# Order of the gate and up products of a mixture-of-experts stage: upper parts of two weight tiles, then their lower parts

**Profiler page.** The page is one execution under the profiler, slowest core; times in us unless marked ns, Lnnn a source line. Parts: engine busy times, 40 slices in busy tenths (PEclk is TensorE's granted clock), DMA queues, the critical chain, the costliest instruction groups (busy, mean ns, idle before and its releaser), DMA issues.

```text
span 2702.1 us, 46433 instructions
## 1 busy us (share of the span) xinstructions
PE 2634.7 (98%) x18206; PEld 2248.2 (83%) x18206; DVE 2009.3 (74%) x1902; ACT 1472.6 (54%) x1448; POOL 90.6 (3%) x82
## 2 busy tenths in 40 slices
PE   8999999999999999999999998999999999999998
PEld 7889898888889888888889897778787878787776
DVE  6666866666666966676667756888888888888887
ACT  5444514445444414455446625677667767776765
POOL 6000006000000000000000000000000000000000
PEclk9999999999999999999999998999999999999999
DMA  8554314555564305555565407999999999999993
GB/s 282 191 187 163 116 34 141 188 193 175 190 201 133 102 32 172 188 197 172 186 186 144 155 3 258 342 345 339 344 343 343 349 341 338 354 341 343 328 352 115
DMA packets 342896, 601.51 MB, mean 223 GB/s; under 512 B 11984, under 2 KB 180816, under 8 KB 342608
## 3 DMA queue, kind: packets, MB, share of 16 engines
q1 hardware_dynamic: 335264, 590.85, 63.1%
q10 hardware_dynamic: 7472, 8.35, 0.9%
HBM read 598.11 MB, written 1.05 MB: 222 GB/s over the span
## 4 chain that ended last, share of the span: by engine, by line
PE 59%; DMA 25%; DVE 8%; ACT 3%; DVEq 2%; issue 1%; ACTq 0%; PEldq 0%; another core or an unknown queue 0%; SPq 0%; PEld 0%
PE ps L2917 13%; DMA raw<-in_ffn_w_down 12%; PE ps L2946 7%; PE ps L2921 6%; PE ps L566 6%; DMA raw<-in_w_in 6%; DVE wlo L315 4%; PE ps L590 4%; PE ps L2951 3%; PE ps L569 3%; DMA work<-in_moe_w_gate 2%; PE ps L855 2%; ACT whi L311 2%; DVEq L317 1%; DMA raw<-in_dn_w_out 1%
## 5 line engine op out<-in xcount | busy, mean ns | idle before, releaser
L315 DVE TENSOR_TENSOR wlo<-raw,whi 128x2048 fp32r<-128x2048 f32 (+1 forms) x394 | 901.6, 2288 | 210.2 <-ACT whi L311 201.4
L311 ACT CAST whi<-raw 128x2048 fp32r<-128x2048 f32 (+1 forms) x394 | 751.5, 1909 | 402.6 <-DMA raw<-in_ffn_w_down 142.7
L2917 PE MATMUL ps<-whi,xboth 128*128 128x512 f32 x1792 | 459.3, 398 | 5.4 <-issue 2.1
L566 PE MATMUL ps<-xboth,whi 128*128 128x512 f32 x1680 | 420.8, 392 | 0.0
L2917 PEld LDWEIGHTS ps<-whi,xboth 128*128 128x128 f32 x1792 | 330.0, 188 | 81.0 <-issue 14.7
L566 PEld LDWEIGHTS ps<-xboth,whi 128*128 128x128 f32 x1680 | 305.3, 189 | 57.2
L315 DVE TENSOR_TENSOR wlo<-U,whi 128x2048 fp32r<-128x2048 f32 x112 | 256.4, 2289 | 53.2 <-ACT whi L311 50.3
L311 ACT CAST whi<-U 128x2048 fp32r<-128x2048 f32 x112 | 214.1, 1912 | 81.3 <-DMA U<-in_moe_w_up 72.4
L569 PEld LDWEIGHTS ps<-xboth,wlo 128*128 128x128 f32 x1680 | 229.2, 190 | 16.4
L2921 PE MATMUL ps<-wlo,xboth 128*128 128x512 f32 x896 | 240.0, 390 | 0.4 <-DVE wlo L315 0.4
L569 PE MATMUL ps<-xboth,wlo 128*128 128x256 f32 x1680 | 234.2, 282 | 0.0
(11 more groups left out here) (545 smaller groups left out, 3604.9 us busy)
## 6 DMA issues: line engine op xcount, KB each, us to landing
raw<-in_moe_w_gate SPq DMA_DIRECT2D x58, 1024.0 KB, 5.6
raw<-in_moe_w_up SPq DMA_DIRECT2D x56, 1024.0 KB, 6.0
U<-in_moe_w_up SPq DMA_DIRECT2D x56, 1024.0 KB, 5.8
U<-in_moe_w_down SPq DMA_DIRECT2D x56, 1024.0 KB, 5.6
raw<-in_ffn_w_gate SPq DMA_DIRECT2D x55, 1024.0 KB, 5.3
raw<-in_ffn_w_up SPq DMA_DIRECT2D x55, 1024.0 KB, 5.2
raw<-in_ffn_w_down SPq DMA_DIRECT2D x55, 1024.0 KB, 4.8
work<-in_moe_w_gate SPq DMA_DIRECT2D x54, 1024.0 KB, 6.0
```

The lines of the kernel that those rows point to most:

```text
L311: act.copy(whi[:, n % SPLIT, 0:width], buf[:, 0:width]).then_inc(hi_ready[n % RAW], 1)
L315: dve.tensor_tensor(wlo[:, n % SPLIT, 0:width], buf[:, 0:width], whi[:, n % SPLIT, 0:width], ALU.subtract).then_inc(split_ready[n % SPLIT], 1)
L566: pe.matmul(ps[:, first_bank + b, :], whi[:, n % SPLIT, c * GW + b * P:c * GW + (b + 1) * P], xboth[:, c].rearrange("p a t -> p (a t)"), s ...
L2917: pe.matmul(dst, part[:, k * C // 2 + c, xhalf(q)], whi[:, (m + k) % SPLIT, c * EW:(c + 1) * EW], start=(k == 0 and c == 0 and part is xhi ...
```

**Old kernel.**

| | before |
|---|---|
| median of 3 runs | 2703.74 us (2702.92 to 2706.0) |
| profiled execution, its own time | 2703.99 us |
| its span in the trace | 2702.1 us |
| TensorE busy, weight loads busy | 2634.7 us (98%), 2248.2 us (83%) |
| VectorE, ScalarE busy | 2009.3 us (74%), 1472.6 us (54%) |
| granted TensorE clock, mean | 0.991 |
| first and last start of a gate or up product (L2917) | 1661.0 and 2673.5 us |
| L2917 (upper parts), L2921 (lower parts): matmuls | 1792, 896 |
| L2946 (down products, upper parts): matmuls | 448 on each part of the hidden group |

**Task.**

```python
def swiglu_2(x, w_gate, w_up, w_down):
    return (jax.nn.silu(x @ w_gate) * (x @ w_up)) @ w_down

def moe_ffn(h, router_w, router_b, w_gate, w_up, w_down):
    ...
    for e in range(N_EXPERTS):          # 8 experts, 1024 -> 3584 -> 1024
        y = swiglu_2(t, w_gate[e], w_up[e], w_down[e]).astype(jnp.float32)
        out = out + gates[:, e:e + 1] * y
    return out.astype(h.dtype).reshape(b, s, d)
```

**Modification.** In `by_token` the single loop over the two tiles `k` of a pair becomes two loops: the first runs the upper products of both tiles, the second the lower products of both. Before, the order was upper 0, lower 0, upper 1, lower 1; it becomes upper 0, upper 1, lower 0, lower 1. `by_token` serves gate and up; the down products are not changed. The two releases `tile_done` stay with the last lower product of their tile.

```diff
                         for part in (xhi, xlo):
                             pe.matmul(dst, part[:, k * C // 2 + c, xhalf(q)], whi[:, (m + k) % SPLIT, c * EW:(c + 1) * EW],
                                       start=(k == 0 and c == 0 and part is xhi), stop=False)
+                for k in range(2):
                     lower(m + k)
                     for c in range(C // 2):
                         mm = pe.matmul(dst, xhi[:, k * C // 2 + c, xhalf(q)], wlo[:, (m + k) % SPLIT, c * EW:(c + 1) * EW],
```

**After the run.** The kernel now needs 3.1% more time.

The kernel with the change took 2788.70 us (median of 4 executions, 2782.81 to 2792.25) against 2703.33 us before: 1.0311 times the time before, 95% interval 1.0299 to 1.0324, or 85 us more. The profiled execution took 2782.81 us with a span of 2781.0 us, so the two traces differ by 78.9 us. Up to the expert stage they run alike: the first gate product starts at 1660.3 us, and at 1661.0 before.

What follows compares the result with a forecast made beforehand. The prediction took TensorE in the expert stage to be bounded by a loop through ScalarE and VectorE; 55 delays of 1.1 us, with small terms either way, summed to 60 us, 2764 us. It forecast 2762 us, range 2735 to 2785.

Steps and rivals of the forecast that it cites:

- The late cast pushes the chain back by 1.1 us in 55 groups, 60 us: Expert stage, gate to down products: ScalarE's later cast delays Silu through hidden part by 1.1 us, 55 groups, 60 us.
- a VectorE addition ahead of the second subtraction, which may add some: Two groups of an item, on VectorE before the second subtraction: may lengthen the delay; no size given.
- the sum: Expert stage: 60 us of delay in all, the addition unsized and some 5 us of relief against it, giving 2764 us.
- The 0.46 us of idleness shows that the chain ends last, so a delay counts in full: Before the down products: idleness occurring 42 times, 20.3 us in 900 us, means any delay there counts fully.
- the loop through ScalarE and VectorE: Expert stage: TensorE is bounded by a loop running through ScalarE and VectorE and back to its down products.
- The up pair has room: Up products, reordered too: their casts lie behind the gate's chain, with room, so no time was added.
- Slower groups relieve the transfers, some 5 us: Late in the expert stage: slower groups ease the transfers, a gain of some 5 us against the delay.
- The other side, transfers as the limit: Before the down products: transfers set the pace, delay hidden, time stays at 2703 us; chance within 0.2% was 0.04.

**Why the prediction was right in direction and too small.**

The main cause of the measured 85 us is a wait of TensorE: 68.3 of the 78.9 us by which the profiled executions before and after differ. With both tiles' lower products at the end, the first gate tile is released only 0.9 us before the second. ScalarE's cast for that release, 1.91 us long, is then still running when the gate is done; Silu, the next cast, a subtraction and the lower part of the hidden group all follow it in order, and TensorE's down products wait for the last of them. That wait grew from 3.1 to 71.4 us on the matmuls' row (from 24.4 to 94.6 us on the weight loader's). With only the gate pair reordered the kernel took 2784.08 us with the same 71.4 us of wait; with only the up pair, 2711.71 us; and with the whole reordering kept, but the hidden group's part taken ahead of the second cast and subtraction, 2704.19 us, which is the time before.

Point by point:

- *The late cast pushes the chain back by 1.1 us in 55 groups, 60 us.* Right. The chain from the gate's end to the hidden group's lower part grew from 5.79 to 6.90 us, and the weight loader's idleness rose from about 0.46 to 1.57 us in the common group. With the additions named next moved out of the chain, the kernel took 57.6 us more than before, close to the 60 us of this term.
- *Two groups of each item (an item is one batch of gathered tokens with its seven groups) have a VectorE addition ahead of the second subtraction, which may add some.* Right in mechanism, left out of the sum. In groups 2 and 3 the matmuls pause for 1.82 to 1.86 us and not 1.16, because VectorE's first subtraction ends later too and the addition no longer fits ahead of the second. With these additions moved behind the hidden part, the wait fell by 11.3 us. The sum should have been about 70 us.
- *The clock.* Absent from the prediction, and the second part of the miss. In the profiled execution the granted clock fell six times within the expert stage, where the profile before has no fall, and a fall cost about 1.60 us (21.46 against 19.86 us for like stretches); every one lay between the down products of group 2 and those of group 4, next to the pauses of 1.82 to 1.86 us. With the additions moved, so that the pauses there were about 1.16 us, the profiled execution had no fall in these groups, and one behind the last group, after a pause of 1.70 us. The median time was then 2761.45 us, near the prediction's 2762 us, because the addition and the falls in these groups are what the forecast lacked. A pause of 1.16 us was thus paid once, and a pause of 1.82 to 1.86 us twice in six of 16 groups. The Trainium skill, page "TensorE: Matmul & The Clock Gate", Part 1, says that the clock is gated by how busy TensorE has been of late and knows two levels, 1.2 and 2.4 GHz; the trace agrees, with a granted clock of 0.50 and 1.00 and the falls next to long pauses.
- *The 0.46 us of idleness shows that the chain ends last, so a delay counts in full.* The conclusion held, the reading was loose. The row is that of the weight loader; on the matmuls' row the wait was 3.1 us in the whole stage, and from 1670 to 2640 us TensorE was busy for 961.22 of 970.00 us. So the stage was not yet bounded by the loop through ScalarE and VectorE, as the prediction had it. The chain had no slack, but it was not yet costing anything, and with the wait gone altogether (the hidden group's part taken first, 2704.19 us) the kernel was no faster than before.
- *The up pair has room.* Not quite: with only that pair reordered the kernel took 8 us more. Within the whole change this does not show, since the wait there is the same with and without it.
- *Slower groups relieve the transfers, some 5 us.* No run shows this term. The wait and the falls make 68.3 + 9.6 = 77.9 us, and the traces differ by 78.9 us, so no gain is seen beside them.
- *The other side, transfers as the limit.* The chain of waits after does name transfers for 56% of the span, but the tiles landed 5.3 us after their issue and waited some 30 us. With the hidden group's part taken first the kernel has the same transfers and the same matmul order, and took 2704.19 us, without the loss.

So the step that failed is the sum: the addition's term was put at nothing where it measured 11.3 us, and the falls of the clock, 9.6 us in the profiled execution and 16 us by estimate in the median, were no term at all.

**What to carry to other kernels.**

When the order of products is changed, look at what each release feeds: two releases drawn together reach the next engine as a queue, and whatever stands behind them in that engine's program order moves back by what no longer fits between them. Price the chain separately for each kind of group, as an addition that fits into a pause in one order lengthens the chain in another. And where a change makes TensorE pause in every group, leave room in the range for its clock.

The Trainium skill, page "Perfetto Trace Analysis", section "Optimization Strategy", says that one gap repeating on the engine that should be saturated can mean that buffers ran out. The 55 gaps here are of that kind in part: with three split buffers each cast waits for a tile's release. But they went away with another order on ScalarE and VectorE and no more buffers. Whether a fourth split buffer would have done it too, no run shows.

**What the runs showed of the hardware that was not expected.**

The granted clock fell for part of a stretch in which TensorE's matmuls paused for no more than 1.86 us at a time and were running for 19.61 of 21.46 us. It did not do so at every such pause: of two like groups 279 us apart, one had a clock of 0.92 and the other 1.00. Executions of one kernel differ too: in the four of the change, the mean clock went from 0.990 to 0.985 and the time from 2782.81 to 2792.25 us. The kernel before differs almost as much, from 2701.75 to 2708.92 us in 16 executions with mean clocks of 0.995 to 0.990, and its profiled execution has no fall among the stage's products. So a mean clock alone doesn't tell where in the kernel it fell.
